# Both modulation units of a gate unit moved into the second attention step of a hybrid diffusion layer

## What was changed

In a gate unit that has three attention steps, the first step no longer holds a modulation unit; the last of its k-tiles of the dense product stands there instead, as in the third step. The second step holds both modulation units, one directly behind the other. In unit 6 (two steps) the first step changes in the same way and the second holds both. Unit 7 has no steps and keeps its order.

```diff
-                    after = k1 if x < 2 else k1 - 1
+                    after = k1 if x == 1 else k1 - 1
                     ending = k == US - 1
                     if not ending:
                         part(k0, after)
...
-                    if x < 2:
-                        at_ = G_S + 3 * k + 1 + x
-                        ada_unit(at_ % RAW, at_ // RAW + i * (3 * US // RAW), 2 * k + x, pt[:, 1, :],
-                                 i + KT if k == 0 and x == 0 else None)
-                        if ending and x == 1:
+                    if x == 1:
+                        for y in range(2):
+                            at_ = G_S + 3 * k + 1 + y
+                            ada_unit(at_ % RAW, at_ // RAW + i * (3 * US // RAW), 2 * k + y, pt[:, 1, :],
+                                     i + KT if k == 0 and y == 0 else None)
+                        if ending:
                             part(0, KT // 2)
...
-                    else:
+                    elif not ending:
                         part(after, k1)
                     if steps:
                         if n + 1 < NS:
                             qk_past(i, n + 1)
                         pv(i, n)
```

## What the kernel has to compute

```python
def modulate_params(cond, w_ada, b_ada):
    m = jax.nn.silu(cond) @ w_ada + b_ada
    return jnp.split(m[:, None, :], N_MOD, axis=-1)

def trunk_layer(x, mod, ...):
    sh1, sc1, g1, sh2, sc2, g2 = mod
    h = rmsnorm(x, n1g) * (1 + sc1) + sh1
    u = h @ w_in
    glu_in, q, k, v, ga, gb = jnp.split(u, SPLITS, axis=-1)
    conv_out = conformer_conv(glu_in, ...)
    att = latent_attention(rope_2d(q), rope_2d(k), v, ctx_k, ctx_v, sink)   # context_attention for the context
    attn_out = att @ w_attn_out
    mixed = (jax.nn.sigmoid(ga) * conv_out + jax.nn.sigmoid(gb) * attn_out) @ w_out
    x = x + g1 * mixed
    ...
```

## Where the time went without the edit

| | |
|---|---|
| time, median of 3 runs | 3079.31 us (3078.32 to 3082.15) |
| the profiled execution | 3080.94 us, span 3079.2 us |
| TensorE (PE) busy over the span | 2965.9 us, 96% |
| VectorE (DVE), ScalarE (ACT) busy | 2168.0 us (70%), 1418.1 us (46%) |
| gate stage, 865 to 1298 us of the span | 433 us, PE busy 432.33 us, DVE 272.23, ACT 148.41 |
| granted TensorE clock in the gate stage | 1.00 |

### Profiler output for the unedited kernel

The page is one execution under the profiler, slowest core; times in us unless marked ns, Lnnn a source line. Parts: engine busy times, 40 slices in busy tenths (PEclk is TensorE's granted clock), DMA queues, the critical chain, the costliest instruction groups (busy, mean ns, idle before and its releaser), DMA issues.

```text
span 3079.2 us, 50658 instructions
## 1 busy us (share of the span) xinstructions
PE 2965.9 (96%) x20078; PEld 2509.8 (82%) x20078; DVE 2168.0 (70%) x2407; ACT 1418.1 (46%) x1627; POOL 325.7 (11%) x448
## 2 busy tenths in 40 slices
PE   5999999999999999999999998799999999999997
PEld 4899999989999999989999997466666666666665
DVE  5778876566666666674244334899999999999997
ACT  3223333333333333333122222477777777777775
POOL 0011210111101111110011111000100000001000
PEclk9999999999999999999999999899999999999998
DMA  9544433554545444453345434899999999999995
GB/s 402 228 145 130 138 121 100 186 191 170 203 165 196 179 184 180 176 189 120 116 175 181 134 120 164 316 375 398 385 376 389 393 393 393 392 390 379 378 402 175
DMA packets 131269, 756.45 MB, mean 246 GB/s; under 512 B 17552, under 2 KB 27840, under 8 KB 56656
## 3 DMA queue, kind: packets, MB, share of 16 engines
q1 hardware_dynamic: 98832, 636.54, 53.8%
q0 software_dynamic: 32272, 117.53, 12.2%
HBM read 686.87 MB, written 60.58 MB: 243 GB/s over the span
## 4 chain that ended last, share of the span: by engine, by line
PE 86%; DVE 5%; DMA 5%; ACT 1%; issue 1%; POOL 0%; DVEq 0%; SPq 0%; POOLq 0%; ACTq 0%
PE pu L1143 23%; PE pu L1150 12%; PE pu L770 10%; PE pu L771 10%; PE pu L772 10%; PE pu L852 3%; PE pu L854 3%; PE pu L855 3%; PE pt L749 2%; PE pt L952 2%; DMA raw<-in_w_ada 2%; PE ps L855 1%; PE ps L854 1%; PE ps L852 1%; PE ps L930 1%
## 5 line engine op out<-in xcount | busy, mean ns | idle before, releaser
L2309 DVE TENSOR_TENSOR elo<-ering,ehi 128x2048 fp32r<-128x2048 f32 x384 | 871.8, 2287 | 93.2 <-ACT ehi L1544 89.3
L1544 ACT CAST ehi<-ering 128x2048 fp32r<-128x2048 f32 x384 | 731.3, 1912 | 242.2 <-PE pu L1150 242.0
L770 PE MATMUL pu<-hhi,whi 128*128 128x320 f32 x2144 | 679.7, 317 | 7.1 <-DVE hlo L2060 5.6
L772 PE MATMUL pu<-hhi,wlo 128*128 128x320 f32 x2144 | 663.3, 309 | 0.0
L771 PE MATMUL pu<-hlo,whi 128*128 128x320 f32 x2144 | 663.1, 309 | 0.0
L770 PEld LDWEIGHTS pu<-hhi,whi 128*128 128x128 f32 x2144 | 403.7, 188 | 16.4 <-issue 9.9
L771 PEld LDWEIGHTS pu<-hlo,whi 128*128 128x128 f32 x2144 | 403.9, 188 | 1.6
L772 PEld LDWEIGHTS pu<-hhi,wlo 128*128 128x128 f32 x2144 | 403.3, 188 | 0.0
L1143 PE MATMUL pu<-ehi,xhi 128*80 128x512 f32 x1024 | 320.7, 394 | 0.0
L1143 PE MATMUL pu<-ehi,xlo 128*80 128x512 f32 x1024 | 319.7, 393 | 0.0
L1150 PE MATMUL pu<-elo,xhi 128*80 128x512 f32 x1024 | 277.4, 392 | 0.0
(11 more groups left out here) (382 smaller groups left out, 4536.9 us busy)
## 6 DMA issues: line engine op xcount, KB each, us to landing
ering<-in_w_experts SPq DMA_DIRECT2D x384, 1024.0 KB, 9.3
raw<-in_w_ada SPq DMA_DIRECT2D x96, 1024.0 KB, 7.7
blocks<-in_w_in SPq DMA_DIRECT2D x72, 512.0 KB, 3.9
raw<-in_w_in SPq DMA_DIRECT2D x34, 1024.0 KB, 5.0
raw<-in_w_attn_out SPq DMA_DIRECT2D x16, 1024.0 KB, 5.7
raw<-in_w_out SPq DMA_DIRECT2D x16, 1024.0 KB, 4.9
gates_tanh<-th POOLq DMA_DIRECT2D x32, 320.0 KB, 2.4
gl<-gates_tanh POOLq DMA_DIRECT2D x32, 320.0 KB, 3.5
```

Of the source, the lines that this page charges most:

```text
L770: nc.tensor.matmul(o, whi[:, dk, w:w + 128], hi[:, kt, cols], start=kt == 0, stop=False)
L772: last = nc.tensor.matmul(o, wlo[:, dk, w:w + 128], hi[:, kt, cols], start=False, stop=kt == kts - 1)
L1544: nc.scalar.copy(ehi[:, j % AHEAD, :], ering[:, slot, :]).then_inc(ex_hi, 1)
L2309: nc.vector.tensor_tensor(elo[:, j % AHEAD, :], ering[:, slot, :], ehi[:, j % AHEAD, :].bitcast(F32), ALU.subtract).then_inc(ex_lo, 1)
```

## Expected

The prediction took TensorE to bound the gate stage (busy 432.33 of 433 us); its own saving less the waits for VectorE's chain came to 2 us lost a group, 8 us for four: 3087 us, range 3077 to 3094.

## Timing with the edit

Run time went up by 0.81%.

The changed kernel took 3106.55 us (median; 3103.7 to 3108.7) against 3081.08 us for the kernel before: ratio 1.0081, 95% interval 1.0071 to 1.0091. It is slower by 25 us where 8 us were forecast, and outside the range. Its profiled execution has a span of 3103.6 us, 24.4 us more than before.

A forecast was written before the change was run, and what follows sets the result against it.

The forecast's parts named there:

- TensorE's own order saves 0.28 us a unit: Gate stage, by TensorE alone: first step 0.33 and 0.90 us shorter, second about 0.95 us longer; 8 us saved over 28 units.
- the 0.95 us of the sum: Second step of a gate unit: predicted lengthening by the second modulation unit, about 0.95 us, from 32 matmuls taking 1.08 us.
- The second step's transposes then run into VectorE's chain, 2 us a group net, 8 us in all: Gate units 1 to 5: transposes come 1.2 us earlier and wait for VectorE's normalised scores; net -0.1 to +0.95 us each.
- the rival in the prediction: Gate stage: VectorE's chain follows TensorE's shorter tail, no wait appears, 8 us saved, 3071 us; chance of faster 0.12.
- The one gap between VectorE and TensorE that was only estimated: Unit 5, between the end of normalising and the second step's transposes: estimated 0.4 us, giving a net of +0.65 us.
- Unit 6 saves 0.3 us, as unit 0 does; the two modulation buffers come free together and three loads bunch, which can only lengthen VectorE's chain: Gate units 0 and 6: -0.3 us each; bunching of three loads as both modulation buffers come free was given no size.

## Review

### Why the prediction had the direction and missed the size

The main cause of the 25 us is a wait that the prediction didn't have. The gate stage has four groups (0 to 3) of eight gate units (0 to 7). Their weights come through a ring of four buffers, and the program starts a load only when the unit that used its buffer is done. In unit 6, the last with attention steps, the first of the two modulation units now runs at the end of the unit instead of its middle. Its buffer takes the weights of unit 7's second modulation unit, and unit 7, which has no attention steps, runs its modulation units at once. The time from the release to the use fell from 10.6 to 2.2 us, and the load takes 5.1 us. TensorE waited for that load four times, 11.3 us in all, and behind three of the waits its clock fell, which cost some 7 us more. With unit 6 alone changed the kernel took 3099.06 against 3082.22 us (ratio 1.0061); with all the others changed and unit 6 as before it took 3092.61 us (1.0039).

- *TensorE's own order saves 0.28 us a unit.* Right. With the pair in the first step, where neither VectorE nor the ring is in the way, the kernel took 3068.34 us, and each unit gained 0.33 us. The second modulation unit adds 0.88 us to the first (1.96 against 1.08 us), not the 0.95 us of the sum.
- *The second step's transposes then run into VectorE's chain, 2 us a group net, 8 us in all.* Right in mechanism and near in size: with units 0 to 5 changed alone three of the four groups took 2.2 us more each, the kernel 10.4 us more, and the waits of TensorE for VectorE rose from 6.8 to 22.8 us. With two taps of the convolution (1.87 us) moved out of that chain, a group took 4.3 us less. That also decides against the rival in the prediction, that the chain would follow TensorE's shorter tail and the time fall to 3071 us. The chain hangs on the last step of the unit before: VectorE's weight split starts 5.26 us behind that step's product with the values before the change and 5.25 us after it. The one gap between VectorE and TensorE that was only estimated, 0.4 us in unit 5, was 0.06 us.
- *Unit 6 saves 0.3 us, as unit 0 does; the two modulation buffers come free together and three loads bunch, which can only lengthen VectorE's chain.* This step failed. It saw that the release moved, but asked only what it does to VectorE's chain and gave it no price. The loads do bunch (the gate weights' median from issue to landing rose from 5.0 to 8.1 us). What cost time was the release itself, in the one unit whose successor uses the buffer at once. The missing term is 2.8 us a group: in the group without a slower clock behind the wait, 4.9 us were lost, of which 2.2 belong to VectorE's chain.
- *A second term behind it, not in the prediction: the clock.* In stretches of 14 to 17 us around the four waits the granted clock was 0.76, 0.90, 1.00 and 0.88 of full speed; in the kernel before it was 1.00 at the ends of the groups. In the second that is 0.10 x 17 / 0.5 = 3.4 us at 1.2 GHz, half of the full 2.4 GHz, which loses about 1.7 us; in all four it is 13.5 us, or some 7 us lost. In groups 1 and 3, where the clock fell, the loss was 6.5 and 6.4 us instead of 4.9.

Together: 4 x 2.2 us for the chain, 4 x 2.8 us for the load, and some 7 us for the clock make 27 us, of the 27.3 by which the gate stage got longer. The sum takes the chain's 2.2 us for group 0 too, where it wasn't measured by itself. The two partial changes add up to more, 10.9 and 20.7 us by the end of the stage: with unit 6 alone changed the clock fell behind all four waits, for some 20 us in all, and one of the waits was 4.7 us long.

### What to carry to other kernels

A matmul group that reads a ring buffer has two times: when it runs, and when its buffer goes back. When one moves, look up which load waits for that buffer, which instruction needs that load, and compare the time between with the load's landing time in the trace. Do it for the odd unit of a loop (the first, the last, the one without the usual filling) and not only for a typical one: here six of seven units had room, and the seventh cost most.

When an engine's order saves time ahead of a step, the saving counts only up to the gap that the step has to its slowest supplier. Put the shift where it leaves the gaps as they are. With the same pair of units one step earlier, the first step is longer by a modulation unit and the second has a k-tile less ahead of its transposes, so these come as before: in the third group's unit 2 the gap stayed at 0.32 us (0.33 before). That turned 25 us lost into 14 us gained.

### What the hardware showed

The clock fell behind rather short waits of TensorE. The stretches of the kernel after from 958.00 us on, with the wait that ends at 962.83 in the first; columns: us, busy time of each engine and instructions, granted clock, DMA share, GB/s:
```profile
958.00:962.80 4.80, 1.94 (x54) 1.35 (x46) 0.00 (x0) 0.87 (x2) 1.93 (x4) 1.00 0.81 280
962.80:966.00 3.20, 3.17 (x42) 2.97 (x43) 0.00 (x0) 0.00 (x0) 0.79 (x2) 0.75 0.96 340
966.00:970.00 4.00, 4.00 (x23) 4.00 (x23) 1.23 (x1) 2.17 (x2) 0.00 (x0) 0.78 1.02 429
```
The stretches around the four waits, in order, same columns:
```profile
776.00:790.00 14.00, 11.26 (x127) 10.19 (x116) 2.29 (x1) 3.04 (x4) 2.71 (x5) 0.76 0.93 361
955.00:972.00 17.00, 14.11 (x187) 13.12 (x186) 3.99 (x3) 3.31 (x5) 2.71 (x5) 0.90 0.78 296
1133.00:1150.00 17.00, 14.14 (x197) 13.14 (x196) 4.26 (x8) 3.15 (x5) 3.65 (x7) 1.00 0.77 278
1320.00:1334.00 14.00, 11.82 (x95) 11.44 (x96) 4.42 (x4) 2.18 (x2) 3.30 (x5) 0.88 0.97 373
```
In the first stretch of all TensorE is busy for 1.94 of 4.80 us at 2.4 GHz, and then, busy all the time, gets 1.2 GHz for about half of the next 7 us. After the change this came behind three of the four waits at the ends of the groups (2.74, 2.89 and 2.77 us), but not behind the third (2.86 us), and with unit 6 alone changed behind all four. The Trainium skill, page "TensorE: Matmul & The Clock Gate", section "HAM oscillation — how this bites in real kernels", describes waits for loads between bursts of matmuls that send the clock to half, so that a wait costs more than its length. The traces agree for three of the four waits, with 6.5 and 6.4 us lost in groups 1 and 3 instead of the 4.9 us of group 2.
